# Second norm beside the gates: order of squares and GELU on ScalarE, pieces per unit, and the engine that sums the gated branches

**Profile.** How to read it: one execution, slowest core, us unless ns; L and a number is a source line. 1 busy time by engine, 2 the same in 40 slices (tenths; PEclk the granted TensorE clock), 3 DMA queues, 4 the chain that set the end, 5 groups by cost and what they waited for, 6 DMA issues and landing times.

```text
span 3557.4 us, 61772 instructions; the slowest of 8 cores (3524.5 to 3557.4 us)
## 1 busy us (share of the span) xinstructions
PE 3218.7 (90%) x21709; PEld 2083.5 (59%) x21709; DVE 2244.4 (63%) x3473; ACT 1357.2 (38%) x2327; POOL 776.3 (22%) x938
## 2 busy tenths in 40 slices
PE   5989998977989898998978799999999989989995
PEld 2555555644656565565645456666666655656563
DVE  5665555654542562465178788888788775767776
ACT  3245555652223322332344345555555541211211
POOL 0010202331224623542351111111111100211213
PEclk8999999988999999999999999999999999999997
DMA  7255542118787987998585575555545225576674
GB/s 206 56 91 77 76 88 49 38 43 156 125 157 133 209 146 162 168 186 179 93 171 110 124 129 101 102 96 105 105 96 105 61 88 182 174 228 222 210 237 120
DMA packets 147743, 462.58 MB, mean 130 GB/s; under 512 B 16232, under 2 KB 57448, under 8 KB 137960
## 3 DMA queue, kind: packets, MB, share of 16 engines
q0 software_dynamic: 67472, 229.06, 39.7%
q1 hardware_dynamic: 70944, 157.55, 14.4%
q10 hardware_dynamic: 9024, 72.03, 5.9%
HBM read 574.95 MB, written 105.43 MB: 191 GB/s over the span
## 4 chain that ended last, share of the span: by engine, by line
PE 69%; DVE 10%; DMA 10%; issue 5%; POOL 3%; ACT 3%; DVEq 0%; SPq 0%; ACTq 0%; POOLq 0%
PE ps L671 43%; PE ps L470 7%; PE ps L751 6%; PE ps L703 5%; PE ps L477 3%; DMA src<-w_g 3%; PE ps L614 2%; PE ps L541 2%; DMA slabP<-w_out 1%; DVE sums L1458 1%; DVE da L1493 1%; DMA actS<-st 1%; POOL acc L1871 1%; DVE cg L1539 1%; DVE row L1617 1%
## 5 line engine op out<-in xcount | busy, mean ns | idle before, releaser
L974 ACT ACTIVATE cp<-ps 128x344 f32<-128x344 f32 x684 | 310.2, 456 | 1048.1 <-PE ps L671 485.9
L470 PE MATMUL ps<-hT,slabA 128*128 128x344 bf16 x2304 | 399.6, 315 | 13.2 <-ACT pst L851 8.4
L671 PE MATMUL ps<-us,src 128*128 128x344 bf16 x2112 | 354.3, 311 | 41.8 <-ACT cp L974 41.5
L671 PE MATMUL ps<-ur,sums 128*128 128x344 bf16 x2112 | 353.1, 310 | 20.9 <-DVE up L1521 20.9
L671 PE MATMUL ps<-ur,src 128*128 128x344 bf16 x2112 | 353.0, 310 | 0.0
L1362 DVE TENSOR_TENSOR T<-ps,cq 128x512 f32<-128x512 f32 (+4 forms) x360 | 217.1, 605 | 214.1 <-PE ps L541 147.5
L916 ACT ACTIVATE PT<-T,negc 128x512 bf16<-128x512 f32 (+4 forms) x360 | 235.0, 654 | 263.5 <-DVE T L1362 110.6
L1521 DVE TENSOR_TENSOR up<-ps,cp 128x344 f32<-128x344 f32 x396 | 202.4, 513 | 176.8 <-ACT cp L974 145.8
L470 PEld LDWEIGHTS ps<-hT,slabA 128*128 128x128 bf16 x2304 | 224.5, 99 | 136.9 <-issue 28.1
L671 PEld LDWEIGHTS ps<-us,src 128*128 128x128 bf16 x2112 | 204.6, 98 | 154.5 <-issue 55.5
L671 PE MATMUL ps<-bp,src 128*128 128x344 bf16 x1536 | 255.0, 314 | 29.0 <-ACT cp L974 23.6
(11 more groups left out here) (158 smaller groups left out, 5555.6 us busy)
## 6 DMA issues: line engine op xcount, KB each, us to landing
dsrc<-wdS ACTq DMA_DIRECT2D x48, 1408.0 KB, 7.4
src<-w_up POOLq DMA_DIRECT2D x55, 768.0 KB, 8.4
src<-w_g POOLq DMA_DIRECT2D x48, 768.0 KB, 11.0
slabP<-w_ap POOLq DMA_DIRECT2D x48, 512.0 KB, 7.8
slabP<-w_out POOLq DMA_DIRECT2D x48, 512.0 KB, 5.8
actS<-st SPq DMA_DIRECT2D x66, 344.0 KB, 3.4
wdS<-w_down POOLq DMA_DIRECT2D x16, 1408.0 KB, 13.3
xt<-x SPq DMA_DIRECT2D x24, 688.0 KB, 7.2
```

Source lines behind the costliest of these rows:

```text
L470: ins = e.matmul(bank(n % 2)[:, 0:TN], lhsT=slabA[slot_of(slab)][:, k, :], rhs=hT[:, k, t * TN:(t + 1) * TN], start=(k == 0), stop=(k == 15))
L671: ins = e.matmul(bank(bk)[:, 0:TN], lhsT=wt[:, k * 128:(k + 1) * 128], rhs=rhs, start=(k == 0 and which in (1, 5, 2)), stop=(k == n - 1), ...
L974: e.activation(out=cp[m - 1][:], in_=bank(i % 2)[:, 0:TN], func=AF.Copy).then_inc(act_done, T.mark(act_done, (f"copy {m}", i)))
```

**Old kernel.**

- time, median of 3 runs: 3561.14 us (3557.07 to 3992.08)
- profiled execution, its own time: 3558.99 us
- its span (slowest core, core 7): 3557.4 us
- busy: PE / DVE / ACT / POOL: 3218.7 / 2244.4 / 1357.2 / 776.3 us
- chain that ended last: PE / DVE / DMA / issue / POOL / ACT: 69% / 10% / 10% / 5% / 3% / 3%
- group 0's norms beside gates, 1100 to 1250 us: PE busy: 133.36 of 150 us
- group 1's norms beside gates, 1475 to 1575 us: PE busy: 88.93 of 100 us
- group 2's first norm pieces beside up units, 1775 to 1900 us: PE busy: 95.66 of 125 us
- start of an output projection, 1350 to 1375 us: PE busy: 14.44 of 25 us, granted clock 0.80
- up units, 2000 to 2650 us: PE busy: 641.04 of 650 us
- GELU (L1028): 132 instructions, 777 ns each

**Computes.**

```python
def mixer_block(...):
    z = h @ w_in + b_in
    ...
    m = sigmoid(g_attn) * (attn @ w_attn_o) + sigmoid(g_pool) * (pool @ w_pool_o)
    return m @ w_out

def conv_ffn(h, w_up, conv_w, conv_b, w_down):
    a = causal_dwconv(h @ w_up, conv_w, conv_b)
    gate, val = jnp.split(a, 2, axis=-1)
    return (gelu(gate, approximate=True) * val) @ w_down

r = r + rmsnorm(mixer_block(rmsnorm(r, mix_pre_g), ...), mix_post_g)
r = r + rmsnorm(conv_ffn(rmsnorm(r, ffn_pre_g), ...), ffn_post_g)
```

**Patch.** Four things are done. `squares_for` is split: where it works the second norm's squares, its first chunk now comes before copy 2 and the rest stays at the end of the unit. The GELU moves on ScalarE from after copy 1 to after copy 2. For groups 0 and 1 the "r1" pieces are cut over seven units instead of five, and the eight "h2" pieces over six units instead of eight. The sum of the two gated branches, `merged`, moves from POOL to VectorE, where it follows `gated` of the same unit; all waits for it name VectorE.

```diff
@@ -747,7 +747,7 @@
                     for t in range(2):
                         n, bk = small_bank()
                         for k in range(16):
-                            p.wait_ge(pool_done, ("m", g, k))
+                            p.wait_ge(dve_done, ("m", g, k))
                             ins = e.matmul(bank(bk)[:, 0:TN],
                                            lhsT=slabP[(g * 32 + 16 + oc) % 3][:, k * 128:(k + 1) * 128],
                                            rhs=mT[:, k, t * TN:(t + 1) * TN], start=(k == 0), stop=(k == 15))
@@ -769,13 +769,14 @@
     for g in range(3):
         first = INDEX["G", g + 1, 0, 0] if g < 2 else INDEX["U", 0, 0, 0]
         POST[first] = (("B", g), "mean 1")
-        cuts = (0, 3, 6, 9, 12, 16) if g < 2 else range(0, 17, 2)
+        cuts = (0, 2, 4, 6, 8, 10, 13, 16) if g < 2 else range(0, 17, 2)
         for n_, (c0, c1) in enumerate(zip(cuts[:-1], cuts[1:])):
             POST[first + 1 + n_] = (("B", g), ("r1", range(c0, c1)))
         two = first + len(cuts) + 1
         POST[two] = (("B", g), "mean 2")
-        for c in range(8):
-            POST[two + 1 + c] = (("B", g), ("h2", c))
+        pieces = ((0,), (1,), (2,), (3,), (4, 5), (6, 7)) if g < 2 else [(k,) for k in range(8)]
+        for n_, ks in enumerate(pieces):
+            POST[two + 1 + n_] = (("B", g), ("h2", ks))
     for g in range(2):
         first = INDEX["D", g + 1, 0, 0]
         for n_, chunk in enumerate((range(0, 4), range(4, 6), range(6, 8), range(8, 10), range(10, 12), range(12, 14),
@@ -1060,13 +1061,14 @@
             e.activation(out=dst[:], in_=tile, func=AF.Square).then_inc(
                 act_done, T.mark(act_done, (name + " one", key, c)))
 
-        def squares_for(i):
+        def squares_for(i, part):
 
             w = squares_beside(i)
             if w is None:
                 return
             key, name, chunks = w
-            for c in chunks:
+            ahead = 1 if name == "squares 2" else 0
+            for c in (chunks[:ahead] if part == "first" else chunks[ahead:]):
                 if name == "squares 2":
                     square_of(mix[:, c, :], key, c, name, [(add_x[c % 4], (key[1], c))])
                 else:
@@ -1099,8 +1101,6 @@
                 if prev is not None:
                     copy(prev, 3)
                 copy(i, 1)
-                if older(i) is not None:
-                    gelu(older(i))
                 post = post_of(i)
                 if post is not None and post[1][0] == "mean":
                     roots("ff norm", post[0][1])
@@ -1113,13 +1113,16 @@
                         load_down(D0 + 1)
                     if i + 2 < NU:
                         load_down(i + 2)
+                squares_for(i, "first")
                 copy(i, 2)
+                if older(i) is not None:
+                    gelu(older(i))
                 if prev is not None:
                     if kind(prev) == "G":
                         gates(prev)
                     elif kind(prev) == "U":
                         taps(prev)
-                squares_for(i)
+                squares_for(i, "rest")
                 if post is not None and post[1] == "mean 1":
                     roots("mix norm", post[0][1])
                 if post is not None and post[1] == "mean 2":
@@ -1201,7 +1204,7 @@
 
         if i >= 2:
             g, c = UNITS[i - 2][1:3]
-            p.wait_ge(pool_done, ("m", g, c))
+            p.wait_ge(dve_done, ("m", g, c))
         else:
             for n in (0, 1):
                 p.wait_ge(put_ast[n], 38 + n)
...
@@ -1566,6 +1569,15 @@
             e.tensor_tensor(out=dst, in0=cg[i % 2][:], in1=cv[i % 2][:], op=ALU.mult).then_inc(
                 dve_done, T.mark(dve_done, ("act", i)))
 
+        def merged(u):
+
+            g, c = divmod(u, 16)
+            p.wait_ge(dve_done, ("gated", u, 1, 1))
+            if g:
+                p.wait_ge(pe_done, ("mix", g - 1, 15, 1))
+            e.tensor_tensor(out=mT[:, c, :], in0=gb[u % 2][0][:], in1=gb[u % 2][1][:], op=ALU.add).then_inc(
+                dve_done, T.mark(dve_done, ("m", g, c)))
+
         def gated(u):
 
             for w in range(2):
@@ -1579,6 +1591,7 @@
                     dst = gb[u % 2][w][:, t * TN:(t + 1) * TN]
                     e.tensor_tensor(out=dst, in0=bank(5 + SMALL["branch", u, w, t] % 3)[:, 0:TN], in1=dst,
                                     op=ALU.mult).then_inc(dve_done, T.mark(dve_done, ("gated", u, w, t)))
+            merged(u)
 
         def post_piece(i):
 
@@ -1594,19 +1607,19 @@
             elif what == "h2":
-                k = arg
                 p.wait_ge(act_done, ("rstd", "r1 norm", g))
+                for k in arg:
...
@@ -1823,15 +1836,6 @@
         for n in range(3):
             load_slabP(n)
 
-        def merged(u):
-
-            g, c = divmod(u, 16)
-            p.wait_ge(dve_done, ("gated", u, 1, 1))
-            if g:
-                p.wait_ge(pe_done, ("mix", g - 1, 15, 1))
-            e.tensor_tensor(out=mT[:, c, :], in0=gb[u % 2][0][:], in1=gb[u % 2][1][:], op=ALU.add).then_inc(
-                pool_done, T.mark(pool_done, ("m", g, c)))
-
         def kept(i):
 
             p.wait_ge(dve_done, ("c22", i))
@@ -1928,7 +1932,6 @@
                 if k == "U" and late >= 0 and late % 5 == 0 and late // 5 < 16:
                     cast_down(late // 5)
                 if k == "G" and a >= 2:
-                    merged(i - 2)
                     load_slabP(g * 32 + a + 1)
                 squares_beside_(i)
                 post_piece(i)
@@ -1936,8 +1939,6 @@
                 i = step[1]
                 k, g, a, b = UNITS[i]
                 if k == "G":
-                    merged(i - 1)
-                    merged(i)
                     load_slabP(g * 32 + 17)
                     load_slabP(g * 32 + 18)
                 else:
...
```

More of the change, by code:

```diff
@@ L1469, in u_pieces @@
                 if g == 1:
-                    p.wait_ge(pool_done, ("m", 2, 15))
+                    p.wait_ge(dve_done, ("m", 2, 15))
                     if v == 6:
@@ L1596, in post_piece @@
             elif what == "h2":
-                k = arg
                 p.wait_ge(act_done, ("rstd", "r1 norm", g))
[L1599 to L1609, removed]
+                for k in arg:
+                    if k >= 2:
+                        p.wait_ge(put_h2[k % 2], (g, k - 2))
+                    else:
+                        for c in range(12, 16):
+                            p.wait_ge(add_x[c % 4], (g, c))
+                    for v, c, t in ((0, k, 0), (1, k + 8, 0), (2, k + 8, 1), (3, k, 1)):
+                        ts = slice(t * TN, (t + 1) * TN)
+                        ins = e.scalar_tensor_tensor(out=h2c[k % 2][:, v, :], in0=mix[:, c, ts],
+                                                     scalar=cvec[:, C_G2 + c:C_G2 + c + 1], in1=rstd[:, ts],
+                                                     op0=ALU.mult, op1=ALU.mult)
+                    ins.then_inc(dve_done, T.mark(dve_done, ("h2", g, k)))
             else:
@@ L2070, in post_piece @@
             elif what == "h2":
[L2071 to L2075, removed]
+                for k in arg:
+                    p.wait_ge(dve_done, ("h2", g, k))
+                    o = (g * 8 + k) * 4 * TN
+                    e.dma_start(out=h2S[:, o:o + 4 * TN], in_=h2c[k % 2][:].rearrange("p v n -> p (v n)")).then_inc(
+                        put_h2[k % 2], T.mark(put_h2[k % 2], (g, k), 16))
             else:
```

**Predicted.** PE sets the time (90% of the span), with an equally long ScalarE-VectorE loop in steady up units. Terms 75 + 3 - 21 - 15 - 10 = +32 us; forecast 3590 us, range 3535 to 3635.

**Effect.** Run time went up by 1.1%.

The changed kernel takes 3598.29 us (median), the kernel before 3561.14 us. The ratio is 1.0106, 95% interval 1.0072 to 1.014: slower by about 37 us. Runs in which one die's cores showed a lower granted clock are left out of every ratio here; the plain medians and ranges hold them too.

What follows compares the result with a forecast made beforehand.

Steps and rivals of the forecast that it cites:

- The GELU enters a loop that was as long as PE's work: Steady up units: the GELU, until now in ScalarE's wait, joins the ScalarE-VectorE loop, as long as PE's 8.17 us; loop becomes 8.8.
- Its size: Up units: with the GELU between copy 2 and the taps, copy 3 comes about 0.65 us later in each unit.
- One mechanism for all up units: About 115 of the 132 up units: the same longer loop through copy 3 costs 75 us more in all.
- Starts of the output projection: Three starts: without sums on POOL the first w_out load issues some 9 us earlier; 7 us saved each, 21 us.
- First square ahead of copy 2: Eight up units beside the second norm's first half: the square moves into ScalarE's wait, saving some 1.9 us each, 15 us.
- Smaller pieces and a freer POOL beside the gates: Gate units: fewer pieces per unit and less POOL work under them save 10 us over two stages.
- The 3 us for VectorE's sums at the flushes: VectorE's added sums, 48 times 0.9 us, lie in slack except at three flushes, where they cost 3 us.

**Why the prediction was right.**

The forecast was 3590 us, slower by some 30 us and within 2%, and 3598.29 us was measured. The main cause is the GELU's new place. With it moved alone the kernel took 3619.51 us (ratio 1.0173), and with the rest of the change but the GELU in its old place 3503 to 3507 us. So the other parts gain, and the GELU turns the gain into a loss.

**The GELU enters a loop that was as long as PE's work: right.** The forecast was that the steady up unit has a loop through ScalarE and VectorE just as long as its matmuls, and that the GELU, until then in a wait outside it, would lengthen it. Before, the GELU ran in ScalarE's wait ahead of copy 2, which still idled 1.79 us behind it. Now copy 2, the GELU, the two first steps of the convolution (taps) and copy 3 run on ScalarE without a gap, then the output c22, four convolution steps, a weight sum and the output c12 on VectorE, then the next copy 2. From copy 2 to copy 3, to c22 and to the next copy 2 are 2.72 + 0.54 + 5.40 us, 8.66 us in all, and 8.67 were measured for nearly every steady unit, against 8.17 us for its 56 matmuls. The Trainium skill, "Perfetto Trace Analysis", section "Tensor Engine Instruction (MATMUL, LD_WEIGHTS)", calls ScalarE's queue strict FIFO. The trace agrees: the first tap had its inputs when copy 2 began at 2207.46, and it starts at 2208.48, directly behind the GELU, which began at 2207.81.

**Its size: 0.65 us a unit forecast, 0.50 measured in the steady units.** Before, copy 3 started 1.00 us after the second tap did, and now 0.85 us after. The missing 0.15 us was a slack of ScalarE's branch: the product that copy 3 reads began at 2205.21 in the trace of before and ended, by the profile's model, at 2206.54, and copy 3 started at 2206.64. In the units before them, in which VectorE forms more sums of weights, the loop was already longer than the matmuls, 8.80 us; there the GELU cost its full size, and they took 9.46 us. Over all up units the forecast was 75 us; with the GELU moved alone they took 66.2 us more.

**A part that the prediction did not see: the last up unit gives some 5 us back.** From the taps of the last up unit but one to those of the last, the mean of the cores was 31.8 us before and 26.7 after (32.77 and 25.80 on the slowest cores); with the GELU moved alone it was 26.6, and with only the GELU back at its old place 30.9 us. ScalarE also issues the load of the first down weights, and before, that instruction stood behind the GELU, which waited for VectorE. The kernel before:

```profile
2939.07 0.78 ACT L1028 ACTIVATE cg<-cg 128x688 f32<-128x688 f32 x1 [11.03 <-DVE cg L1542]
2939.17 0.82 ACTq L1044 DMA_DIRECT2D dsrc<-wdS  x2
...
2945.57 0.89 DVE L1458 TENSOR_TENSOR dsum<-dsrc 128x1408 bf16<-128x1408 bf16 x1 [4.71 <-DMA dsrc<-wdS]
...
2948.57 2.45 PE L671 MATMUL ps<-ra,dsrc 128*128 128x344 bf16 x8 [6.80 <-ACT cp L974]
```

The GELU waited 11.03 us for the convolution, the load went out behind it, VectorE waited 4.71 us for the data and PE 6.80 us at the end of that chain. With the GELU later, the load is ahead of that wait, and PE waited 0.37 us at the same place. In means over the cores, 93 of the last 98 units took 48 us more together, some 0.5 us each; this last one gave 5 us back and the other four 1 us. That leaves 42 us for the stretch (41 in the medians) and not 49.

**One mechanism for all up units: too simple.** Beside the h2 pieces the units grew by 10.4 us in nine, and there it was VectorE's own wait for the GELU: with its product of GELU and value put behind the output c11 the stretch fell from 95.4 to 86.7 us, while the steady unit stayed at 8.67 us. VectorE was full there, so pauses of 0.72 to 1.39 us for the GELU were lost; in the steady unit they only took the place of the wait for copy 3. Over the whole kernel that move of the product was worth some 20 us (3594.0 against 3573.26 us side by side); 11 us of them are placed, the rest is not.

**Starts of the output projection: right in kind, 21 us forecast, 17 measured.** POOL's weight load stood behind sums of the gated branches that it did not need, and PE waited for the weights. With the sums alone moved to VectorE the three crossings were 16.8 us shorter, and PE's idle time for w_out fell from 33.3 to 13.4 us. What the forecast did not take off is the second load: its buffer is free only when the gate units' last product is done, and PE still waited 2.90 us in place of 10.19.

**First square ahead of copy 2: the size of this term failed.** ScalarE's first square of the second norm was to run in the wait ahead of copy 2 and give 15 us; with the GELU at its old place those units took 6.6 us less (100.7 against 107.3 us). At that place the DMA that adds the input had not landed, and the square waited 1.9 to 3.5 us for it with copy 2 behind it, in seven of the eight units on the profiled core. In the changed kernel the GELU's cost in the same units, 7.5 us when moved alone, takes all of that: 107.3 us before, 106.9 after.

**Smaller pieces and a freer POOL beside the gates: right, 10 us forecast, 13.1 measured.** The sums of the gated branches on VectorE alone gave 4.2 of them; the rest belongs to the smaller pieces and the first square, which no run separates. The 3 us for VectorE's sums at the flushes were right as well: the last gate unit of each group took 10.2 to 10.3 us after 9.26, and 10.2 with those sums moved alone.

So the sum, +32 us, is also what the stretches give, but not term by term. The up units' terms came to +60 net as forecast (75 less 15) because a cost 9 us too large for the GELU and a gain 8 us too large for the square canceled. The mechanism was right; that the net agrees so closely is luck. The measured 37 us hold some 5 us that the stretches do not place.

**What to carry to other kernels.**

Before an instruction is moved into a "wait", follow the loop of waits from one unit to the next over all engines, and see whether the new place lies inside it. An engine busy for 38% of the span can still have a stretch without slack. An instruction that waits for a late input belongs behind those that need nothing of it, and that goes for DMA issues too: a load behind a sum or a GELU goes out when that one is done. And when a change has several parts, one kernel for each large part shows gains that their sum hides: here, all but the GELU's move made the kernel faster (3503 to 3507 us).

**What the runs showed of the hardware that was not expected.**

A sum on POOL and one on VectorE that overlapped both took longer. In the kernel before, POOL's sum of the gated branches takes 1.65 us as a rule; beside a VectorE sum of weights (0.69 us alone) both took some 3 us:

```profile
1497.94 1.12 DVE L1458 TENSOR_TENSOR sums<-src 128x1024 bf16<-128x1024 bf16 x1 [3.73 <-DMA src<-w_g]
...
1498.43 3.12 POOL L1832 TENSOR_TENSOR mT<-gb,gb 128x688 bf16<-128x688 f32 x1
1499.16 2.94 DVE L1458 TENSOR_TENSOR src<-src 128x1024 bf16<-128x1024 bf16 x1
```

VectorE's ended at 1502.10, some half a microsecond after POOL's. The Trainium skill, "SBUF — State Buffer", section "SBUF: two separate sides", says that the two engines share a pair of ports, and that whichever first starts an instruction that needs the pair (on VectorE, for one, an instruction with two SBUF inputs) holds it to the end of that instruction, while the other stands. VectorE's row agrees: it ends as if it had waited for POOL's end. POOL's own 3.12 us, 1.47 us more than as a rule, are accounted for only in part: a VectorE sum begun earlier ran until 1499.06, the first 0.63 us of them. What took the rest is not shown. On VectorE, in the changed kernel, the same sum of the gated branches took 875 ns (874 to 877) in all 48 cases, about half of POOL's; with that sum moved alone one of them took 2197 ns.

In the up units beside the norm, too, VectorE's first convolution step, 0.93 us as a rule, took 1.69 us at 1814.40, while POOL's sum of squares ran (1.63 us from 1813.72).
